# A block kernel on TensorE: where the later modulation vector is summed, and how many PSUM banks the conv transposes use

## What was changed

All eight steps on three engines go. The 4096 columns come in 16 pieces of 128 x 2048 (piece n: rows of step n // 2; even pieces carry shift_f and scale_f, odd ones gate_m and gate_f), loaded into three buffers. After the group of slot 2 + n, TensorE multiplies piece n by the conditioning column and adds it up in PSUM: bank 7 for the even pieces, bank 6 for the odd ones, from slot 2 to slot 17. The bias is added by VectorE where it copies the two banks out at slot 18. Since banks 6 and 7 are taken, the 12 conv transposes alternate between banks 4 and 5: a transpose waits for the copy of the one two before it, where it waited for the one four before it.

```diff
-    for n, slot in enumerate((1, 5, 7, 9, 11, 13, 15, 16)):
-        put(slot, "ada2", n)
+    for n in range(2 * KT):
+        put(2 + n, "ada2", n)
...
GpSimd
-            pool.memset(acc2[:, :], 0.0).then_inc(sg["acc2_zeroed"], 1)
+            pool.memset(bias2[:, :, :], 0.0).then_inc(sg["bias2_zeroed"], 1)
...
-                pool.tensor_tensor(acc2[:, 2048:4096], acc2[:, 2048:4096],
-                                   (ada2_even, ada2_odd)[k % 2][:, :], ALU.add).then_inc(sg["acc2_late"], 1)
...
+            def ada2_load(n):
+
+                k, part = n // 2, n % 2
+                if n >= 3:
+                    pool.wait_ge(sg["ada2_used"], n - 2)
+                if part == 0:
+                    pool.dma_start(ada2[n % 3][:, :], ada_rows[:, k, 3 * D:5 * D]).then_inc(sg[f"ada2_landed{n % 3}"], 16)
                 else:
+                    pool.dma_start(ada2[n % 3][:, 0:D], ada_rows[:, k, 2 * D:3 * D]).then_inc(sg[f"ada2_landed{n % 3}"], 16)
+                    pool.dma_start(ada2[n % 3][:, D:2 * D], ada_rows[:, k, 5 * D:6 * D]).then_inc(sg[f"ada2_landed{n % 3}"], 16)
...
ScalarE
-                nc.scalar.activation(late[:, :], late[:, :], ACT.Copy, scale=small["cond"][:, k:k + 1]
-                                     ).then_inc(sg["ada2_scaled"], 1)
...
VectorE
-                dve.scalar_tensor_tensor(out=acc2[:, 0:2048], in0=ada2[:, :], scalar=small["cond"][:, k:k + 1],
-                                         in1=acc2[:, 0:2048], op0=ALU.mult, op1=ALU.add
-                                         ).then_inc(sg["acc2_step"], 1)
...
-                    dve.tensor_copy(dst, psum[:, 4 + j, :].rearrange("p (c d) -> p c d", c=NT)
+                    dve.tensor_copy(dst, psum[:, 4 + n % 2, :].rearrange("p (c d) -> p c d", c=NT)
                                     ).then_inc(sg["turn_copied"], 1)
...
-                    dve.tensor_copy(mod_rows_f[:, :], psum[:, 7, :]).then_inc(sg["modf_rows"], 1)
+                    dve.tensor_tensor(mod_rows_f[:, :], psum[:, 7, :], bias2[:, 0, :], ALU.add
+                                      ).then_inc(sg["modf_rows"], 1)
...
TensorE
-                    if n >= 4:
-                        pe.wait_ge(sg["turn_copied"], n - 3)
-                    if n == 10:
-                        pe.wait_ge(sg["modf_copied"], 1)
-                        pe.wait_ge(sg["gates_copied"], 1)
+                    if n >= 2:
+                        pe.wait_ge(sg["turn_copied"], n - 1)
...
-                        last = turn_op(psum[:, 4 + j, P * cc:P * cc + P], src[:, P * cc:P * cc + P], ident)
+                        last = turn_op(psum[:, 4 + n % 2, P * cc:P * cc + P], src[:, P * cc:P * cc + P], ident)
...
-                mod_rows_sum(7, small["ones"][:, :], acc2[:, D:3 * D], True, True).then_inc(sg["modf_rowed"], 1)
...
+            def ada2_sum(n):
+
+                k, part = n // 2, n % 2
+                pe.wait_ge(sg[f"ada2_landed{n % 3}"], sum(32 if i % 2 else 16 for i in range(n % 3, n + 1, 3)))
+                if n == 0:
+                    pe.wait_ge(sg["h_whole"], KT)
+                cond = small["cond"][:, k:k + 1].to_broadcast([P, 32])
+                for i in range(4):
+                    last = mm(psum[32 * i:32 * i + 32, 7 - part, :], cond, ada2[n % 3][:, 512 * i:512 * i + 512],
+                              start=k == 0, stop=k == KT - 1)
+                if k < KT - 1:
+                    last.then_inc(sg["ada2_used"], 1)
+                else:
+                    last.then_inc(sg["gates_rowed" if part else "modf_rowed"], 1)
```

More of the change, by code:

```diff
@@ L180 @@
     "ada_landed7",
-    "ada2_landed", "ada2_even_landed", "ada2_odd_landed", "ada2_scaled", "stage_landed0", "stage_landed1",
-    "consts_set", "acc1_zeroed", "acc2_zeroed", "cond_ready", "acc1_step", "acc1_done", "x_squared", "x_rms", "x_normed",
+    "ada2_landed0", "ada2_landed1", "ada2_landed2", "ada2_used", "stage_landed0", "stage_landed1",
+    "consts_set", "acc1_zeroed", "bias2_zeroed", "cond_ready", "acc1_step", "acc1_done", "x_squared", "x_rms", "x_normed",
     "vecs_turned", "vecs_copied", "x_turned", "modm_rowed", "modm_rows", "modm_turned", "modm_copied",
@@ L185 @@
     "w_hi_ready", "w_lo_ready", "group_done", "acc_full", "dt_full", "act_drained", "dve_drained",
-    "acc2_step", "acc2_late", "modf_rowed", "modf_rows", "modf_turned", "modf_copied", "gates_rowed",
+    "modf_rowed", "modf_rows", "modf_turned", "modf_copied", "gates_rowed",
     "gates_stored", "gates_copied", "acum_stored", "cum_landed0", "cum_landed1",
@@ L254, in hybrid_block @@
         mod_rows = arena("mod_rows", [P, S], F32, 96)
[L255 to L258, removed]
+        ada2 = (arena("ada2_0", [P, 2048], F32, 40), arena("ada2_1", [P, 2048], F32, 48),
+                arena("ada2_2", [P, 2048], F32, 100.0625))
+        bias2 = arena("bias2", [P, 2, S], F32, 108.0625)
         dtf = arena("dtf", [HS, 8, S], F32, 60)
@@ L332, in hybrid_block, with late_col @@
             for kind in range(4))
+        def late_col(part, n):
+            return 3 * D + 512 * n if part == 0 else 512 * n + (2 * D if n < 2 else 4 * D)
         VW, VB, VMIX, VFFN, VSSD, VRET = 0, 64, 80, 88, 96, 104
@@ L392, in _ @@
                           allow_slow_non_contiguous=True).then_inc(sg["small_landed"], 16)
-            sp.wait_ge(sg["acc2_zeroed"], 1)
-            sp.dma_start(acc2[0:1, :], b_ada[0:1, 2048:6144]).then_inc(sg["bias2_landed"], 16)
+            sp.wait_ge(sg["bias2_zeroed"], 1)
+            for part in range(2):
+                for n in range(4):
+                    sp.dma_start(bias2[32 * n:32 * n + 1, part, :],
+                                 b_ada[0:1, late_col(part, n):late_col(part, n) + 512]).then_inc(sg["bias2_landed"], 16)
             sp.dma_start(stage[:, 0, 0:1024].rearrange("p (k n) -> p k n", k=KT),
@@ L479, in _ @@
                 rms("x_squared", t + 1, slice(t, t + 1), D, "x_rms")
[L481 to L499, removed]
-                else:
-                    pool.wait_ge(sg["acc2_late"], k)
-                pool.tensor_tensor(acc2[:, 2048:4096], acc2[:, 2048:4096],
-                                   (ada2_even, ada2_odd)[k % 2][:, :], ALU.add).then_inc(sg["acc2_late"], 1)
[L504 to L507, removed]
+            def ada2_load(n):
[4 more added lines that the diff above has]
+                    pool.dma_start(ada2[n % 3][:, :], ada_rows[:, k, 3 * D:5 * D]).then_inc(sg[f"ada2_landed{n % 3}"], 16)
+                else:
+                    pool.dma_start(ada2[n % 3][:, 0:D], ada_rows[:, k, 2 * D:3 * D]).then_inc(sg[f"ada2_landed{n % 3}"], 16)
+                    pool.dma_start(ada2[n % 3][:, D:2 * D], ada_rows[:, k, 5 * D:6 * D]).then_inc(sg[f"ada2_landed{n % 3}"], 16)
             def ssd_a(cc):
@@ L583, in ret_tail @@
                 rms("ry_squared", cc + 1, slice(4, 4 + HR), DV, "ry_rms")
-            stages = {"ada2": ada2_step, "ssd_a": ssd_a, "ssd_b": ssd_b, "ssd_tail": ssd_tail,
+            stages = {"ssd_a": ssd_a, "ssd_b": ssd_b, "ssd_tail": ssd_tail,
                       "ret_rotate": ret_rotate, "ret_a": ret_a, "ret_tail": ret_tail}
@@ L588, in _ @@
             pool.wait_ge(sg["modm_rowed"], 1)
-            ada2_load(0)
-            ada2_late_load(0)
+            for n in range(3):
+                ada2_load(n)
             for i in range(4):
@@ L596, in _ @@
                                    ).then_inc(sg["h_odd"], 1)
+            for n in range(3, 2 * KT):
+                ada2_load(n)
             for G in range(1, G_UP):
@@ L653, in _ @@
                 w_round(G)
-            def ada2_step(k):
-                act.wait_ge(sg[("ada2_even_landed", "ada2_odd_landed")[k % 2]], 16 * (k // 2 + 1))
-                late = (ada2_even, ada2_odd)[k % 2]
-                nc.scalar.activation(late[:, :], late[:, :], ACT.Copy, scale=small["cond"][:, k:k + 1]
-                                     ).then_inc(sg["ada2_scaled"], 1)
             def cum_load(cc, half):
@@ L761, in merged_split @@
                     nc.scalar.activation(a_hi[:, k, :], mer[:, k, :], ACT.Copy).then_inc(sg["mer_rounded"], 1)
-            stages = {"ada2": ada2_step, "cum_load": cum_load, "dt_soft": dt_soft, "dt_scan": dt_scan,
+            stages = {"cum_load": cum_load, "dt_soft": dt_soft, "dt_scan": dt_scan,
                       "rotary_tables": rotary_tables, "silu": silu,
@@ L790, in drain @@
                         if name == "z0" and j == 0:
-                            act.wait_ge(sg["acc2_step"], KT)
-                            act.wait_ge(sg["acc2_late"], KT)
+                            act.wait_ge(sg["modf_rowed"], 1)
+                            act.wait_ge(sg["gates_rowed"], 1)
                         dst, f = zT[:, j, 512 * (name == "z1"):][:, 0:512], ACT.Silu
@@ L803, in drain @@
                         if name == "v0" and j == 0:
-                            act.wait_ge(sg["gates_rowed"], 1)
+                            act.wait_ge(sg["gates_copied"], 1)
```

(13 more changed lines are left out.)

## The computation

```python
cond = jax.nn.silu(c)                                   # 1024
mod = cond @ w_ada[l] + b_ada[l]                        # w_ada: 1024 x 6144
shift_m, scale_m, gate_m, shift_f, scale_f, gate_f = jnp.split(mod[:, None, :], 6, axis=-1)

h = rmsnorm(x, norm_mix_w[l]) * (1.0 + scale_m) + shift_m
proj = h @ w_in[l]
z, xbc, dt_raw, q, k, v, g, gate_a, gate_b = _split(proj, IN_SIZES)
y_ssd = ssd_mixer(xbc, z, dt_raw, ...)                  # xbc goes through a causal conv over 4 tokens and a SiLU
y_ret = retention_mixer(q, k, v, g, positions, ...)
merged = sigmoid(gate_a) * (y_ssd @ w_branch_ssd[l]) + sigmoid(gate_b) * (y_ret @ w_branch_ret[l])
x = x + gate_m * (merged @ w_out[l])

h = rmsnorm(x, norm_ffn_w[l]) * (1.0 + scale_f) + shift_f
gate, up = jnp.split(h @ w_gate_up[l], 2, axis=-1)
x = x + gate_f * ((silu(gate) * up) @ w_down[l])
return rmsnorm(x, norm_final_w)
```

## The kernel as it stood

| what | value |
|---|---|
| time, median of 3 runs | 1007.19 us (1005.99 to 1007.5) |
| span of the profiled execution, first to last instruction | 1004.8 us |
| TensorE (PE) busy | 947.6 us, 94% |
| VectorE (DVE) busy | 504.8 us, 50% |
| ScalarE (ACT) busy | 375.5 us, 37% |
| GpSimd (POOL) busy | 150.9 us, 15% |
| mean granted TensorE clock | 0.985 of full speed |

### Its profile

How to read it: one execution, slowest core, us unless ns; L and a number is a source line. 1 busy time by engine, 2 the same in 40 slices (tenths; PEclk the granted TensorE clock), 3 DMA queues, 4 the chain that set the end, 5 groups by cost and what they waited for, 6 DMA issues and landing times.

```text
span 1004.8 us, 10882 instructions
## 1 busy us (share of the span) xinstructions
PE 947.6 (94%) x4315; PEld 779.8 (78%) x4315; DVE 504.8 (50%) x558; ACT 375.5 (37%) x501; POOL 150.9 (15%) x125
## 2 busy tenths in 40 slices
PE   2589888999999999999999999899999999999997
PEld 2378766788888888888888888688888888888885
DVE  5788988657763364552424255633333333322126
ACT  2455555353333533313522322444443444411211
POOL 2322444313421042210000000200000000000001
PEclk9999899999999999999999999999999999999999
DMA  9848684553335252122444322132233232242212
GB/s 374 271 139 234 215 246 131 107 134 89 92 120 113 69 113 69 58 84 47 121 121 152 113 98 84 56 112 83 83 94 114 83 122 87 101 138 96 84 42 83
DMA packets 66154, 119.93 MB, mean 119 GB/s; under 512 B 3650, under 2 KB 35506, under 8 KB 63042
## 3 DMA queue, kind: packets, MB, share of 16 engines
q1 hardware_dynamic: 55186, 97.61, 33.3%
q0 software_dynamic: 2432, 16.79, 4.7%
q10 hardware_dynamic: 8498, 4.99, 2.0%
HBM read 117.24 MB, written 2.14 MB: 119 GB/s over the span
## 4 chain that ended last, share of the span: by engine, by line
PE 81%; DVE 7%; issue 6%; POOL 3%; DMA 1%; SPq 1%; ACT 0%; DVEq 0%; POOLq 0%; ACTq 0%
PE psum L1615 8%; PE psum L1617 8%; PE psum L1616 8%; PE psum L1356 7%; PE psum L1358 7%; PE psum L1357 7%; PE psum L1353 6%; PE psum L1354 6%; PE psum L1355 6%; PE psum L1635 4%; PE psum L1634 4%; PE psum L1636 4%; POOL acc L502 2%; DVE w_lo L888 1%; DVE acc L914 1%
## 5 line engine op out<-in xcount | busy, mean ns | idle before, releaser
L888 DVE TENSOR_TENSOR w_lo<-stage,w_hi 128x1024 fp32r<-128x1024 f32 x111 | 150.6, 1360 | 205.0 <-ACT w_hi L631 204.7
L631 ACT ACTIVATE w_hi<-stage 128x1024 fp32r<-128x1024 f32 x111 | 117.0, 1059 | 264.3 <-PE psum L1355 108.7
L1615 PE MATMUL psum<-a_hi,w_hi 128*128 128x512 f32 x352 | 137.6, 391 | 3.3 <-POOL a_lo L610 3.3
L1617 PE MATMUL psum<-a_hi,w_lo 128*128 128x512 f32 x352 | 137.7, 391 | 0.0
L1616 PE MATMUL psum<-a_lo,w_hi 128*128 128x512 f32 x352 | 137.5, 391 | 0.0
L1356 PE MATMUL psum<-w_hi,a_hi 128*128 128x512 f32 x320 | 128.4, 401 | 0.0
L1358 PE MATMUL psum<-w_hi,a_lo 128*128 128x512 f32 x320 | 125.3, 392 | 0.0
L1357 PE MATMUL psum<-w_lo,a_hi 128*128 128x512 f32 x320 | 125.3, 392 | 0.0
L1262 DVE TENSOR_TENSOR w_lo<-stage,w_hi 128x1024 fp32r<-128x1024 f32 x44 | 54.9, 1250 | 123.5 <-ACT w_hi L855 123.5
L1353 PE MATMUL psum<-a_hi,w_hi 128*128 128x512 f32 x256 | 104.3, 407 | 6.4 <-ACT xp L787 3.4
L1354 PE MATMUL psum<-a_lo,w_hi 128*128 128x512 f32 x256 | 102.3, 399 | 0.0
(11 more groups left out here) (230 smaller groups left out, 1425.8 us busy)
## 6 DMA issues: line engine op xcount, KB each, us to landing
stage<-in_w_in_dram SPq DMA_DIRECT2D x32, 1024.0 KB, 7.7
stage<-in_w_gate_up_dram SPq DMA_DIRECT2D x44, 512.0 KB, 4.4
stage<-in_w_down_dram SPq DMA_DIRECT2D x22, 512.0 KB, 4.0
ada<-in_w_ada_dram SPq DMA_DIRECT2D x8, 1024.0 KB, 14.2
ada<-in_w_ada_dram POOLq DMA_DIRECT2D x8, 1024.0 KB, 5.1
ada_even<-in_w_ada_dram POOLq DMA_DIRECT2D x4, 1024.0 KB, 7.2
ada_odd<-in_w_ada_dram POOLq DMA_DIRECT2D x4, 1024.0 KB, 5.1
dec<-acum_rows ACTq DMA_DIRECT2D x8, 512.0 KB, 6.5
```

Of the source, the lines that this page charges most:

```text
L631: nc.scalar.activation(w_hi[:, G % RING, :], stage[:, load % 2, 1024 * half:1024 * half + 1024], ACT.Copy).then_inc(sg["w_hi_ready"], 1)
L888: dve.tensor_tensor(w_lo[:, G % RING, :], stage[:, load % 2, 1024 * half:1024 * half + 1024], w_hi[:, G % RING, :].bitcast(F32), ALU.subtr ...
L1615: mm(psum[:, j, :], wh, a_hi[:, k, :], start=k == 0, stop=False)
L1617: last = mm(psum[:, j, :], wl, a_hi[:, k, :], start=False, stop=k == KT - 1)
```

## Expected

TensorE's slots were taken to bound the kernel from about 60 us on. With 15.6 us more and 17 to 19 us less, it should be 2 to 4 us faster: 1004 us, between 996 and 1012.

## Timing with the edit

Change in run time: -0.66%.

The changed kernel takes 999.69 us (median of four runs, 999.03 to 1000.42) against 1006.73 us for the kernel before in the same comparison (four runs, 1005.99 to 1007.5): 7.0 us less, ratio 0.9934 with a 95% interval of 0.9922 to 0.9946. The time lies in the range that was forecast and moved the way that was forecast, but about twice as far as the 3 us of the forecast's middle.

The account below looks back on a forecast made before the run.

Parts of the forecast that it names:

- Holes in TensorE's slots, made by VectorE: From 100 to 160 us: late VectorE leaves TensorE idle 11.2 us, and lowered clock costs about 5.2 us more.
- The wait that it named, of the transposes for the SiLU: Between 100 and 160 us: a transpose waits for the SiLU behind VectorE's late convolution, 4.8 us in two waits.
- About 17 us come back: TensorE's idle time and low clock: 13 of 16.4 us close, and some 4 us more in slots to either side.
- 0.93 us a piece and 0.1 us more in each slot, 14.6 us net: TensorE's queue: sixteen pieces 14.8 us, two sums that go save 1.85 us, 32-column form adds 1.6 us.
- The two banks cost perhaps 1 us: PSUM banks taken for the sums: perhaps 1 us, mostly in x0, where four transposes come in one slot.
- Few waits for the loads: Piece loads: the rate of before, a megabyte a slot, with three buffers; few waits expected.
- The rival, half of the holes stay and the time is 1014 us: TensorE waits for late pieces or bank copies: 8.5 us back against 15.6, time 1014 us; chance of slower 0.29.

## Review

### Why the prediction was right in direction and too small in size

**The main cause.** In the kernel before, VectorE ran late from about 60 to 180 us (busy for 101.8 of 120 us, for 19.79 of 20 at its fullest), and TensorE waited for it. What delayed it most were GpSimd's eight adds of 128 x 2048. Beside five of them (four of about 4.75 us, one of 6.52) a VectorE instruction took 4.8 to 5.6 us, a convolution step up to 5.10 us in place of 0.75. In all that cost VectorE 22.7 us, more than its own eight modulation steps (18.8 us). With the adds alone cut to 64 columns the kernel before fell from 1005.86 to 985.5 us, by 20.4 us; with VectorE's steps alone cut it fell to 994.54 us, by 11.3 us. With both loads put back into the changed kernel on spare tiles the time rose from 999.69 to 1006.44 us, while each alone cost only 1.5 and -0.1 us. So the change gained by freeing VectorE of both, and paid for it on TensorE.

**"Holes in TensorE's slots, made by VectorE": right, though the path was only read in part.** The prediction read idle time and a lowered clock between 100 and 160 us and blamed VectorE's lateness. After the change PE is busy for 59.56 of those 60 us at a granted clock of 1.00, against 48.77 us at 0.83, 1.00 and 0.91 before. The wait that it named, of the transposes for the SiLU, is 4.8 us of the 11.2 us of idle time there. The rest stood before the products of a group: 3.4 us for the drain `xp` and 3.1 us for the remainder `w_lo`.

**"About 17 us come back": the term that was mis-sized.** The time fell by 7.0 us although TensorE took on more. Sixteen pieces at 1.2 us are some 19 us, and the two sums that went had taken 2 us of the queue (1.9 us between the products around them and 0.1 us behind); so about 17 us were added and about 24 us came back. A second way confirms this size: the kernel before with the adds cut still has the two sums and 3.4 us of idle time from 60 to 200 us, where the changed kernel has 0.95, so it should be 17 - 2.5 = 14.5 us faster than the changed kernel, and is by 14.2 us (985.5 against 999.69).

The prediction took 13 of 16.4 us between 100 and 160 us, and 4 us in the slots to either side. From 60 to 200 us, PE was idle for 16.9 us and the mean clock was 0.93, a loss of some 10 us more; after, it is idle for 0.95 us in that stretch and the clock is 1.00. Nearly all of it closed, also at the edges: from 60 to 80 us PE was busy for 16.64 us at 0.83 before and is busy for 19.48 us at 1.00 after.

There is also a slip in the prediction's sum: 15.6 us more and 17 to 19 us less make 1.4 to 3.4 us, not 2 to 4, and nothing in it says where the 19 comes from. The forecast of 3 us hardly depends on it.

**What the prediction did not see.** It named the steps on three engines together as what fills VectorE and never asked how steps on GpSimd could. The mean of a convolution step, 1021 ns where most of the 48 take 750, stood in the trace of before, and so did a scaling of 16x512 at 4.82 us. From these the relief could have been put at about 18.8 + 22.7 = 41.5 us of VectorE's time, which speaks for nearly all holes closing.

**"0.93 us a piece and 0.1 us more in each slot, 14.6 us net": a little low.** The piece takes 1.2 us of TensorE's queue in place of 1.03, 17 us net. Most of what was missed is the price of going in and out of the 32-column form. That the pieces are paid in full once the holes are closed was right: cutting 12 of the 16 to 16 columns brought 9.2 us, where the timelines give 10.1.

**"The two banks cost perhaps 1 us": a little high.** One wait of 0.4 us can be laid to them. That small cost rests on VectorE's slack: in the kernel with both loads put back, the wait for the copy of a transpose is 4.3 us. The change of banks was not run alone.

**"Few waits for the loads": right.** No wait for a landed piece is in the trace of the changed kernel.

**The rival, half of the holes stay and the time is 1014 us: did not happen.** Its nearest form is the kernel with both loads put back, where TensorE waits for a copy of the two banks as the rival has it, and even there the time is 1006.44 us: from 60 to 200 us PE is idle for 5.2 us, against 16.9 in the kernel before. That it equals the time of the kernel before is a coincidence, since the pieces are still in the queue.

**What was not settled.** How much of the loss before is idle time and how much is the lowered clock beside it can only be read from the stretches, and was not separated by a run. ScalarE's eight scalings were not put back alone; with them in place and the adds gone the kernel ran in 985.5 us with 3.4 us of idle time left from 60 to 200 us, so they can have cost little more than that. Why the savings of the two loads (20.4 and 11.3 us) exceed together what the holes held was argued and not shown.

### What to carry to other kernels

Before work is moved off a helper engine, compare the mean time of the busy engine's instructions with the time of the same shape in a quiet stretch: the difference is what the helper costs it, and here it was larger than the work that the busy engine did itself (22.7 against 18.8 us). The gain of such a move ends when the waits are gone, and what the work costs on the bounding engine then counts in full: of about 24 us recovered, 17 went into the pieces. Two loads that are cheap one at a time (1.5 and -0.1 us) can cost 6.8 us together, so slack is spent once.

### What the runs showed of the hardware that was not expected

- An elementwise add on GpSimd that reads two SBUF tiles stops a VectorE instruction with two SBUF inputs that starts while it runs, until the add is done: the longest convolution step was 5.10 us with adds of 4.75 us, the longest is 0.755 us without them. VectorE's one-input scaling of 16x512 was held too, 4.82 us in place of 0.47. Copies out of PSUM beside an add kept their 0.68 us. Where VectorE's step had started first, it kept its 2.35 us and the add took 6.52 us.
- The same 128 x 2048 add on GpSimd took 4.75 us with two different tiles and mostly 3.6 us (up to 4.2) where both inputs and the output were one tile.
- Four float32 products with 32 stationary columns each and 512 moving columns, in four column groups, take 1.2 us of TensorE's queue together, with the change from the full-width form and back in it; two such sets in a row start 0.88 us apart. The Trainium skill ("TensorEngine Tiling (Array Packing)", section "Key Properties") states that changing the tiling mode drains TensorE; the gap of 0.48 us around a piece of only 16 columns, against 0.23 us between two products of a group, is in line with that but doesn't show the drain by itself.
